# The last chunk of an MLP in another order, two weight blocks made at another place, and more warm-up products

### What is the reference?

```python
def mix_and_mlp(x, proj, o_gla, ...):
    ...
    x = x + g1 * mix
    h2 = modulate(x, norm2_w, sh2, sc2)
    return x + g2 * (jnp.square(jax.nn.relu(h2 @ w_mlp1)) @ w_mlp2)
...
    return rmsnorm(x, final_norm_w)
```

### What does the change do?

It has three parts.

- `FILL` goes from (16, 1) to (18, 2): two more warm-up products ahead of the first sum of squares, and one more behind it.
- In the first matrix of the MLP the weight block `w1_high`/`w1_low` (2, 6) is made ahead of the sums `t_made` of the pair before, and (3, 0) right behind the second addition, on ScalarE and VectorE alike.
- In the last chunk TensorE takes j = 0 to 4 of both sets s first, then j = 5 and 6 of s = 0 and of s = 1. Half 1 is then complete four products (of 12 passes each) ahead of the end in place of two. Its sums are taken behind the first of the four. Of its eight scalings VectorE takes three and GpSimd with ScalarE five, in place of six and two. The squares of half 0 of the first four tiles, which were made and summed with those of half 1, now come late, and VectorE sums five of half 0 among its last reads.

```diff
+EARLY_READS = 20
+LATE_PARTS = ((0, 5), (0, 6), (1, 5), (1, 6))
+OUT_ORDER = (range(KT), (0, 1, 2, 3, 6, 4, 7, 5))
...
-FILL = (16, 1)
+FILL = (18, 2)
...
-OUT_DVE = (6, 6)
+OUT_DVE = (3, 6)
 OUT_POOL = tuple(KT - _n for _n in OUT_DVE)
-
-OUT_ORDER = ((0, 1, 2, 6, 3, 7, 4, 5), (0, 1, 2, 3, 6, 4, 7, 5))
...
+        def late_bank(s, j, q):
+
+            return bank(q) if j == 5 else product_bank(s, ACC_A, q)
...
-            sqx_sum = acc2[:, :]
-            for m in range(1, 4):
-                pool.wait_ge(sq3_made, m + 1)
-                if m > 1:
-                    pool.wait_ge(sqx_summed, m - 1)
-                pool.tensor_tensor(sqx_sum, sqx[:, 0, :] if m == 1 else sqx_sum, sqx[:, m, :], ALU.add).then_inc(sqx_summed, 1)
+            two = slice(HALF, N)
+            for n, m in enumerate((2, 1, 3)):
+                pool.wait_ge(sq3_made, n + 2)
+                if n > 0:
+                    pool.wait_ge(sqx_summed, n)
+                pool.tensor_tensor(acc2[:, two], sqx[:, 0, two] if n == 0 else acc2[:, two], sqx[:, m, two],
+                                   ALU.add).then_inc(sqx_summed, 1)
...
-            def last_sums(n, half):
-                cols = slice(half * HALF, (half + 1) * HALF)
-                pe.wait_ge(acc3_made, 3 + 2 * n)
-                pe.matmul(bank(2 + n), ones, acc2[:, cols], start=True, stop=False)
-                if n == 1:
-                    pe.wait_ge(sq3_made, 11)
-                    pe.matmul(bank(2 + n), ones, sqx[:, 5, cols], start=False, stop=False)
-                pe.wait_ge(sq3_made, 4 + 4 * (n + 1))
-                pe.matmul(bank(2 + n), ones, sqx[:, KT - 1, cols], start=False, stop=True).then_inc(sums3_done, 1)
+                second_products(1, c, odd, first)
...
+            def last_product(s, j, slot, banks, begins, reads):
+
+                for q in range(2):
+                    if reads is not None:
+                        pe.wait_ge(x_added, at + reads + q)
+                    for kp in range(2):
+                        for n, (w, x) in enumerate(((0, 0), (0, 1), (1, 0))):
+                            ins = pe.matmul(banks(q), slots2[slot][:, w, q, kp, :], tset[0][j][kp][:, x, :],
+                                            start=begins and kp == 0 and n == 0, stop=kp == 1 and n == 2,
+                                            skip_group_check=True)
+                    ins.then_inc(prod_done, 1)
...
+            def early_product(s, j):
+
+                pe.wait_ge(w2_lo, w_at + s * NPART + (j + 1))
+                if s == 0:
+                    pe.wait_ge(t_loaded[j], (NCK - 1) * 32)
+                if j == 0:
+                    pe.wait_ge(x_added, at - NPROD + s * NPROD)
+                elif j == 1 and s == 0:
+                    pe.wait_ge(x_added, at - 2)
+                acc = PARTS[j][0]
+                last_product(s, j, j, lambda q: product_bank(s, acc, q), PARTS[j][3],
+                             10 * s + 2 * ADDS_TO[j] + 1 if j in ADDS_TO else None)
+
+            def late_product(s, j):
+
+                pe.wait_ge(w2_lo, w_at + s * NPART + (j + 1))
+                if s == 0:
+                    pe.wait_ge(t_loaded[j], (NCK - 1) * 32)
+
+                last_product(s, j, j - 5 if s else j, lambda q: late_bank(s, j, q), j == 5,
+                             (7, EARLY_READS + 1)[s] if j == 5 else 9 + 10 * s)
+
+            def last_sums(dst, cols, accs, squares):
+                pe.wait_ge(acc3_made, accs)
+                pe.matmul(dst, ones, acc2[:, cols], start=True, stop=False, skip_group_check=True)
+                for n, (m, count) in enumerate(squares):
+                    pe.wait_ge(sq3_made, count)
+                    ins = pe.matmul(dst, ones, sqx[:, m, cols], start=False, stop=n == len(squares) - 1, skip_group_check=True)
+                ins.then_inc(sums3_done, 1)
...
-            chunk(NCK - 1, 0, between=lambda: last_sums(0, 1))
-            last_sums(1, 0)
+            for s in range(2):
+                for j in range(5):
+                    early_product(s, j)
+            late_product(*LATE_PARTS[0])
+            last_sums(bank(4), slice(HALF, N), 3, ((7, 8),))
+            for part in LATE_PARTS[1:]:
+                late_product(*part)
+            pe.wait_ge(rs3_log, 1)
+            last_sums(bank(4), slice(0, HALF), 8, ((5, 15), (7, 16)))
...
             w1_high(2, 5, 0, True)
+            w1_high(2, 6, 0, True)
             for j in T_ORDER[:2]:
                 t_high(1, 1, j, "plain")
             first_out(2, 0)
@@ -1904,10 +1952,9 @@
             t_high(1, 1, 1, "plain")
             t_high(1, 1, 2, "plain")
             t_high(1, 1, 5, "plain")
-            w1_high(2, 6, 0, True)
+            w1_high(3, 0, 1)
             t_high(1, 1, 4, "plain")
             t_high(1, 1, 6, "plain")
-            w1_high(3, 0, 1)
             next_out(2, 0)
             w1_high(3, 1, 1)
...
+
+            def late_high(j):
+
+                act.wait_ge(prod_done, at + 10 + 2 * (j - 5) + 2)
+                act.activation(slots2[j - 5][:, 0, :, :, :], operand(1, j), ACT.Copy).then_inc(w2_hi, 1)
+
...
+            for read, m in ((7, 0), (8, 2), (9, 1), (10, 3)):
+                square_out(read, m, two)
+            late_high(5)
+            late_high(6)
+            for read, m in ((17, 4), (18, 6), (19, 5), (20, 7)):
+                square_out(read, m, two)
+            square_out(21, 0, one)
+            square_out(22, 2, one)
+            last_rsqrt(0, two, bank(4), bank(5))
+            square_out(23, 1, one)
+            square_out(24, 3, one)
+            scale_out(0, 3, two)
+            scale_out(0, 4, two)
+            square_out(25, 4, one)
+            square_out(26, 6, one)
+            scale_out(0, 5, two)
+            scale_out(0, 6, two)
+            square_out(27, 5, one)
+            square_out(28, 7, one)
+            last_rsqrt(1, one, bank(4), bank(0))
+            scale_out(0, 7, two)
+            for k in range(OUT_DVE[1], KT):
+                scale_out(1, k, one)
...
             w1_low(2, 5, 0)
             for j in T_ORDER[:2]:
                 t_low(1, 1, j)
+            w1_low(2, 6, 0)
             for n in (1, 2, 3):
                 t_made(1, 1, n, "plain")
             t_low(1, 1, 1)
             t_low(1, 1, 2)
             add_out(2, 0, 1, ACC_A, 4, 1, 1)
+            w1_low(3, 0, 1)
             t_made(1, 1, 4, "plain")
-            w1_low(2, 6, 0)
             t_low(1, 1, 5)
-            w1_low(3, 0, 1)
             t_low(1, 1, 4)
             t_low(1, 1, 6)
...
-            chunk(NCK - 1, True)
-
-            def sum_out(n, sq, m, cols):
+
+            at, last_w = (NCK - 1) * (2 * NPROD), 2 * NCK - 1
+            one, two = slice(0, HALF), slice(HALF, N)
+
+            def read_last(s, j, count, q, src):
+
+                row, half = PARTS[j][1:3]
+                m = 4 * s + 2 * q + row
+                dve.wait_ge(prod_done, at + count)
+                if j in READ_BEFORE:
+                    dve.wait_ge(x_added, at + (10 * s + 2 * READ_BEFORE[j] + q + 1))
+                to = slice(half * HALF, (half + 1) * HALF)
+                stt(out=XR[m][:, to], in0=src, scalar=mods[:, 3, m:m + 1], in1=XR[m][:, to], op0=ALU.mult,
+                    op1=ALU.add).then_inc(x_added, 1)
+
+            def read_early(s, j, pairs=(0, 1)):
+                for q in pairs:
+                    read_last(s, j, 10 * s + 2 * j + q + 1, q, product_bank(s, PARTS[j][0], q))
+
+            def read_late(n):
+                s, j = LATE_PARTS[n]
+                for q in range(2):
+                    read_last(s, j, EARLY_READS + 2 * n + q + 1, q, late_bank(s, j, q))
+
+
+            def late_low(j):
+
+                dve.wait_ge(w2_hi, last_w * NPART + (j + 1))
+                w = slots2[j - 5]
+                tt(w[:, 1, :, :, :], operand(1, j), w[:, 0, :, :, :].bitcast(F32), ALU.subtract).then_inc(w2_lo, 1)
+
+            def sum_out(n, sq, m, cols, first=None):
 
                 dve.wait_ge(sq3_made, sq)
                 if n > 1:
                     dve.wait_ge(acc3_made, n - 1)
-                tt(acc2[:, cols], acc2[:, cols], sqx[:, m, cols], ALU.add).then_inc(acc3_made, 1)
-
-            one, two = slice(0, HALF), slice(HALF, N)
-            def scale_out(n, half, blocks):
-
-                cols = slice(half * HALF, (half + 1) * HALF)
+                tt(acc2[:, cols], acc2[:, cols] if first is None else sqx[:, first, cols], sqx[:, m, cols],
+                   ALU.add).then_inc(acc3_made, 1)
+
+            def scale_out(n, cols, src, blocks):
+
                 dve.wait_ge(rs3_made, n + 1)
                 for k in blocks:
-                    stt(out=XR[k][:, cols], in0=bank(4 + n), scalar=one_col("fw", k), in1=XR[k][:, cols], op0=ALU.mult,
+                    stt(out=XR[k][:, cols], in0=src, scalar=one_col("fw", k), in1=XR[k][:, cols], op0=ALU.mult,
                         op1=ALU.mult).then_inc(out_made, 1)
 
-            read(NCK - 1, 1, 4, (0,))
```

(89 more changed lines are left out.)

### Where does the old version spend its time?

The page is one execution under the profiler, slowest core; times in us unless marked ns, Lnnn a source line. Parts: engine busy times, 40 slices in busy tenths (PEclk is TensorE's granted clock), DMA queues, the critical chain, the costliest instruction groups (busy, mean ns, idle before and its releaser), DMA issues.

```text
span 1107.4 us, 15371 instructions
## 1 busy us (share of the span) xinstructions
PE 1082.2 (98%) x5058; PEld 864.4 (78%) x5058; DVE 824.6 (74%) x1070; ACT 509.2 (46%) x818; POOL 306.4 (28%) x280
## 2 busy tenths in 40 slices
PE   7999999999999999999999999999999999999996
PEld 3578888877888888787888888888778888888884
DVE  4887869636544897799877787777987777777776
ACT  5547533355624313576666666666422222222234
POOL 1000006386201354013232323323322222222323
PEclk9999999999999999999999999999999999999998
DMA  9523331101013556226757576667746844864604
GB/s 367 217 96 114 112 116 39 30 28 39 20 38 133 216 184 226 77 76 244 289 225 268 227 263 229 241 253 282 296 167 241 340 177 181 326 253 179 250 1 152
DMA packets 58897, 199.74 MB, mean 180 GB/s; under 512 B 5601, under 2 KB 6881, under 8 KB 58337
## 3 DMA queue, kind: packets, MB, share of 16 engines
q1 hardware_dynamic: 58848, 199.11, 48.0%
HBM read 139.32 MB, written 59.77 MB: 180 GB/s over the span
## 4 chain that ended last, share of the span: by engine, by line
PE 49%; DVE 4%; issue 1%; POOL 0%; DVEq 0%; ACT 0%; ACTq 0%; POOLq 0%
PE ob L1357 13%; PE main L1399 13%; PE sm L1357 10%; PE sm L1399 8%; PE ob L1399 6%; DVE XR L2606 1%; DVE XR L2673 1%; DVE slot L2437 1%; DVE stage L2487 0%; DVE stage_last L2487 0%; DVE slot L2432 0%; DVE t_tmp L2480 0%; DVE t_tmp L2471 0%; DVE hid L2494 0%; DVE hid L2473 0%
## 5 line engine op out<-in xcount | busy, mean ns | idle before, releaser
L1357 PE MATMUL ob<-h_sum,slot 128*128 128x512 f32 x504 | 124.3, 396 | 2.6 <-DVE slot L2432 2.6
L939 PE MATMUL main<-a_hi,w_hi 128*128 128x512 f32 x376 | 125.7, 415 | 0.0
L1813 ACT ACTIVATE slot<-raw 128x512 fp32r<-128x512 f32 x80 | 50.2, 631 | 157.2 <-PE main L1399 75.2
L939 PE MATMUL main<-a_lo,w_hi 128*128 128x512 f32 x376 | 116.6, 391 | 0.0
L939 PE MATMUL main<-a_hi,w_lo 128*128 128x512 f32 x376 | 116.3, 390 | 0.0
L1357 PEld LDWEIGHTS ob<-h_sum,slot 128*128 128x128 f32 x504 | 95.8, 190 | 24.6 <-DVE slot L2432 3.1
L2606 DVE SCALAR_TENSOR_TENSOR XR<-main,mods,XR 128x512 f32<-128x512 f32 x112 | 83.3, 748 | 32.2 <-PE main L1399 30.5
L939 PEld LDWEIGHTS main<-a_hi,w_lo 128*128 128x128 f32 x376 | 70.6, 188 | 15.6
L939 PEld LDWEIGHTS main<-a_lo,w_hi 128*128 128x128 f32 x376 | 70.6, 188 | 15.6
L939 PEld LDWEIGHTS main<-a_hi,w_hi 128*128 128x128 f32 x376 | 66.9, 188 | 17.9 <-issue 5.8
L1399 PE MATMUL main<-t_even,slot 128*128 128x512 f32 x336 | 79.3, 392 | 0.0
(11 more groups left out here) (354 smaller groups left out, 2477.0 us busy)
## 6 DMA issues: line engine op xcount, KB each, us to landing
hidden_kept<-stage SPq DMA_DIRECT2D x98, 512.0 KB, 4.0
raw<-wstream SPq DMA_DIRECT2D x60, 512.0 KB, 4.3
t_even<-hidden_kept SPq DMA_DIRECT2D x56, 512.0 KB, 5.7
raw<-wstream SPq DMA_DIRECT2D x16, 1024.0 KB, 5.9
stage<-hidden_kept SPq DMA_DIRECT2D x21, 512.0 KB, 5.5
stage_last<-hidden_kept SPq DMA_DIRECT2D x21, 512.0 KB, 6.3
wmod<-wm SPq DMA_DIRECT2D x4, 2048.0 KB, 23.4
mbuf<-wm SPq DMA_DIRECT2D x16, 512.0 KB, 3.9
```

Of the source, the lines that this page charges most:

```text
L939: ins = pe.matmul(main[:, bank, half * HALF:(half + 1) * HALF], w[:, slot, k, :], x[:, half * HALF:(half + 1) * HALF], start=begin, stop=end)
L1357: ins = pe.matmul(hid_bank(acc, odd), slots1[j][:, w, kp, :], parts[x][:, kp, :], start=PARTS[j][3] and kp == 0 and m == 0, stop=kp == KP ...
L1813: act.activation(slots2[j][:, 0, :, :, :], operand(s, j), ACT.Copy).then_inc(w2_hi, 1)
```

### What were the times without the change?

| | |
|---|---|
| time, median of 3 runs | 1108.83 us (1107.26 to 1110.53) |
| the profiled execution: its time | 1109.23 us |
| its span in the profile | 1107.4 us |
| TensorE busy | 1082.2 us (98%) |
| VectorE busy | 824.6 us (74%) |
| ScalarE busy | 509.2 us (46%) |
| GpSimd busy | 306.4 us (28%) |
| mean granted TensorE clock | 0.993 |
| granted clock 31 to 33 us, and 520 to 525 us | 0.50, and 0.67 |
| the first 16 warm-up products | 11.42 us, from 3.22 us on |
| end of the residual read of the last product | 1094.63 us |

### What was predicted before the run?

The prediction took TensorE (98% busy) to bound the kernel nearly everywhere, so only its few waits and the tail could give time back. Terms -0.5, -0.9 and +1.0 gave about -0.4, so 1108.4 us, range 1105.0 to 1111.2.

### What happened to the run time?

The edit hardly moved the run time (+0.22%).

The changed kernel took 1110.1 us (median of 20 runs, 1108.44 to 1113.59) and the kernel before 1108.48 us (20 runs, 1105.7 to 1110.53). The ratio is 1.0022, 95% interval 1.0015 to 1.0028: a little slower, by about 2.4 us.

What follows compares the result with a forecast made beforehand.

Steps and rivals of the forecast that it cites:

- the tail ends about 1 us later: Last chunk: last residual read and last scaling come about 2 us later, freer store queue returns about 1; net +1.0 us.
- The last residual read: Tail: behind VectorE's three scalings, four reads and four sums it ends near 1096.6, against 1094.63 before.
- The freer store queue: Tail: half 1 leaves early, its stores no longer queue behind one another; gives back about 1 us of the 2 lost.
- the clock holding somewhere: TensorE's clock falls at the start and in the MLP: -0.9 us for the chance that one does not happen.
- TensorE gains 0.5 us, or 2.2 if the clock holds too: MLP, pair 2: block 6 made sooner removes its 2.63 us wait, but the addition then holds the product until near 521.1.
- I expect 0 here: Start: added warm-up products fill a 1.54 us gap that ends anyway when the sums arrive; the later clock fall stays.
- The three terms: Weight blocks -0.5 us, chance that the clock holds somewhere -0.9 us, warm-up products 0; the tail's +1.0 is apart.

### Why was the prediction right or wrong?

The prediction was 1108.4 us, no change to speak of; measured were 1110.1 us and a ratio of 1.0022. That lies in the stated range and within 0.3%, but the kernel is measurably slower, by about 2.4 us, where the sum came to 0.4 us faster. The tail was forecast to lose because VectorE's additions hold back the last residual reads. That mechanism and its sign were right; its size was not.

**The main cause.** In the new order of the last chunk, token half 0 of the output tiles 0 to 3 is complete only among the last four products, where it was complete with half a chunk still to come. In the profiles the last residual read of these tiles ends 20.3 us ahead of the end of the last product before the change (1073.58 and 1093.83 us), and 4.8 us ahead of it after (1084.96 and 1089.72 us). Their squares, which GpSimd had added in that time, are now added by VectorE, together with those of tiles 4 and 6, when it is full with reads and scalings, and TensorE waits for the sum behind its last product (2.68 us). The new last chunk alone cost 0.24% (interval 0.13 to 0.36), 2.7 us. With four additions of half 0 left out on top of that (tiles 1 and 3, which are late only now, and 4 and 6, which the kernel before fitted between its reads), the ratio was 0.9997 (0.9986 to 1.0009): the loss was gone. That kernel kept the new order of the products, the scalings and the stores. It leaves out two additions that the kernel before also had, so it shows what the late additions cost together, not what each costs. With them on TensorE in place of VectorE the last sum still ended 6.0 us behind the last product, against 5.9 with them on VectorE and 2.64 in the kernel before.

**The step that failed: "the tail ends about 1 us later".** Alone, the new last chunk ended 2.7 us later, 1.7 us more than this term of the sum. It was made of two terms, and both were off.

- The last residual read was to end near 1096.6 against 1094.63, 2 us later. The reason was right in its main part: VectorE does the additions ahead of it. The three scalings counted with them do not hold it by themselves: with the additions gone and the scalings kept, the last read ended 0.79 us behind the last product, as before the change. The size was too small: measured from the last product it ended 3.85 us behind in place of 0.80, so 3.05 us later. One us of that is a cost I had not counted. GpSimd's scalings of half 1 run to 1090.11 us, and one of VectorE's additions beside them took 1.59 us in place of 0.69, another 0.80. With the scalings of GpSimd and ScalarE taken away, all four took 0.68 to 0.70 us each. GpSimd was held as well: its five scalings took 6.76 us beside the additions, and 6.32 and 6.33 us in the two kernels that do not have them on VectorE there. The Trainium skill's "SBUF — State Buffer", section "Who interferes with whom", says that a VectorE instruction with two SBUF inputs contends with a GpSimd instruction that reads SBUF. The trace agrees: the additions read SBUF twice and were held. The scalings and residual reads, which take one input from PSUM, ran at about 0.7 us each with GpSimd at work (2.06 us for three, 1.40 for two).
- The freer store queue was to give back 1 us of it, for which there was no working. The prediction's own figures spoke against it: nine stores of 0.64 us from 1101.1 on end at 1106.9, against 1104.60 (1093.91 + 10.69) before, 2.3 us later and not 1. From the second square root's end (the exponential, 1097.82 before and 1098.36 after) to the end of the span it is 9.6 us before and 9.0 after, so it gave 0.5 us. One store of half 1 still waited behind the second square root. With the scalings of half 1 all ahead of it, another 1.0 us came back in the profile.

**A rival that was not seen: the clock in the tail.** I allowed for the clock holding somewhere (-0.9 us), never for a new fall. TensorE now waits 2.68 us behind its last product, and in the profiled execution the granted clock then went to 0.52, which made the last four passes 3.36 us long in place of 1.98: 1.4 us. In the run with the new last chunk alone the same wait of 2.69 us led to no fall. So it is a cost that some executions have, and how many is not known.

**The weight blocks: "TensorE gains 0.5 us, or 2.2 if the clock holds too".** Both branches were seen. Alone, the move shortened the stretch by 0.6 us with the clock falling behind a wait of 2.14 us; in the changed kernel's profile the wait was 1.79 us, the clock held, and the stretch was 1.9 us shorter. With four of the late additions moved to TensorE the wait here was 2.14 us again and the clock held, so the length of the wait alone does not decide it. In all five profiles with the blocks in the old place the clock fell behind a wait of 2.63 to 2.65 us, and in the three with the new place it fell once; whether the shorter wait makes the fall rarer is not shown by so few. Over many runs the move alone shows no difference (0.9997, interval 0.9988 to 1.0006). The releaser of the wait became the addition, as forecast: the product needed two things, and the block was only the later one.

**The warm-up products: "I expect 0 here".** Measured alone they gave 0.11% (interval 0.02 to 0.20), about 1.2 us, so this term was too small. Nothing seen speaks against its reason: with the gap filled the clock still fell at 29.24 us in that run's profile, and with the old number of products it did not fall in two of five. The gap of 1.54 us, however, was not a fixed property of the old start: in the five profiles with 16 products it was 1.54, 1.05, 0.37 us and twice nothing, as the products themselves took 11.42 to 12.96 us. What brought the gain stays open.

**What the three terms add up to.** The blocks, the clock and the warm-up products were forecast to gain 1.4 us (0.5, 0.9 and 0), and measured one by one they gained 1.5 us (0.3, which is within the noise, and 1.2). That this agrees is luck, as the parts do not. The three ratios multiplied (1.0024 x 0.9997 x 0.9989) give 1.0010, the whole change 1.0022. The intervals of the parts (about 0.001 to either side each) are as wide as the gap, so whether the parts hinder each other is not settled either. In its result the whole change is level with the new last chunk alone (1.0024).

### What carries over to other kernels?

When the last work is put in a new order so that one half can leave early, ask what of the other half then becomes late: here additions moved from an idle engine's time into the last 5 us, onto the long queue of VectorE, and cost more than the early stores saved. Under a tail, look at what the engine with the most queued work does ahead of the instruction that everything waits for, and put its deferrable work (here the scalings of the finished half) behind that instruction, where it idles 3 to 5 us for the square root anyway. When a product waits for two things, making one of them sooner gives only the distance to the other.

### What did the runs show of the hardware?

One kernel differs from execution to execution, and its time goes with how far TensorE's clock fell in it. In its 20 executions the changed kernel had a mean granted clock from 0.997 (1108.44 us) over 0.995 (1108.81 to 1110.13 us) down to 0.991 (1113.59 us). One fall makes 12 products 1.6 us longer (4.60 against 2.97), so a spread of 5 us is about three falls, by estimate. The second set of modulation products kept the full clock in four of the eight profiled executions (2.77 us) and lost it in the other four (4.46 us before the change, 4.14 us with only the warm-up products changed), and the fuller start did not decide it. The Trainium skill's "TensorE: Matmul & The Clock Gate", section "What's actually happening", says that the window over which the chip judges TensorE's activity is free-running and does not begin anew with the kernel, and that the same kernel therefore measures differently from run to run. What is seen here is in line with that. A single pair of profiles can therefore show a lead of 4 us that the runs do not have.
